# SiLU in one ScalarE step for the convolution blocks of the main half, their pieces stored from ScalarE's queue

### Which function is being tuned?

```python
h = _rmsnorm(x, norm_pre_mix)
proj = h @ w_in                       # q, k, v inputs (3072 channels), gate, a, b, u
xp = concat([conv_buf, qkv_in])
conv = sum(conv_w[j] * xp[:, j:j + L] for j in range(4))
qkv = silu(conv)                      # silu(x) = x * sigmoid(x)
q = _l2norm(q) * 128 ** -0.5;  k = _l2norm(k)
beta = sigmoid(b);  g = -exp(a_log) * softplus(a + dt_bias)
...                                   # chunked gated delta rule, decay = exp(gc_i - gc_j)
o_a = _rmsnorm(o_a, norm_gdn_out) * silu(gate)
...                                   # pooling, output projection, squared-ReLU MLP
```

### Which lines change?

All 120 blocks are marked `silu`. For the 72 blocks of the main half the taps are no longer halved; one ScalarE `Silu` writes the bf16 piece in place of Tanh and of VectorE's product; the store moves from SyncE's queue to ScalarE's. The cost model of `schedule` no longer counts VectorE's product for them, so the static order may shift. Gate blocks keep Tanh.

```diff
-            s.update(silu=(len(fb) < 48), c0=c0, n=n, r0=(c0 if half == 0 else 12 + c0), w=n + 3 + (16 if s["last"] else 0),
+            s.update(silu=True, c0=c0, n=n, r0=(c0 if half == 0 else 12 + c0), w=n + 3 + (16 if s["last"] else 0),
```

### Where does the old version spend its time?

How to read it: one execution, slowest core, us unless ns; L and a number is a source line. 1 busy time by engine, 2 the same in 40 slices (tenths; PEclk the granted TensorE clock), 3 DMA queues, 4 the chain that set the end, 5 groups by cost and what they waited for, 6 DMA issues and landing times.

```text
span 2030.9 us, 41865 instructions; the slowest of 8 cores (2009.9 to 2030.9 us)
## 1 busy us (share of the span) xinstructions
PE 1833.3 (90%) x14420; PEld 1240.5 (61%) x14420; DVE 997.2 (49%) x1949; ACT 661.3 (33%) x1426; POOL 570.8 (28%) x664
## 2 busy tenths in 40 slices
PE   4769888998887998869988999999999999999996
PEld 3546566675555676646655666666666666666554
DVE  4857677766776574662426142332414233231345
ACT  3535566664554544345433100101010100101031
POOL 5531565654446655332000020201111020100011
PEclk9889999999999998889999999999999999999887
DMA  9575334233333345342767656555655646454537
GB/s 223 179 146 97 61 75 87 56 67 69 79 76 80 60 96 132 67 84 54 169 132 162 104 94 115 86 123 79 124 88 100 109 84 115 76 103 73 95 51 140
DMA packets 152730, 203.55 MB, mean 100 GB/s; under 512 B 49840, under 2 KB 137136, under 8 KB 137520
## 3 DMA queue, kind: packets, MB, share of 16 engines
q0 software_dynamic: 19952, 112.79, 34.6%
q1 hardware_dynamic: 125664, 83.87, 15.6%
q10 hardware_dynamic: 6912, 4.20, 0.7%
HBM read 270.37 MB, written 38.27 MB: 152 GB/s over the span
## 4 chain that ended last, share of the span: by engine, by line
PE 74%; DVE 7%; DMA 6%; issue 5%; ACT 4%; POOL 2%; DVEq 0%; ACTq 0%; SPq 0%; another core or an unknown queue 0%; POOLq 0%
PE pb L1215 48%; PE pb L1071 14%; DMA arena<-xp 2%; DVE arena L1357 2%; PE pb L1175 2%; DMA arena<-xm 2%; PE pb L1173 2%; PE pb L1177 1%; PE pb L1049 1%; PE pb L1106 1%; DMA arena<-xr 1%; DVE arena L1378 1%; DVE arena L1542 1%; DMA arena<-sc_vT 1%; ACT arena L1861 0%
## 5 line engine op out<-in xcount | busy, mean ns | idle before, releaser
L1215 PE MATMUL pb<-hT,wbuf 128*128 128x347 bf16 (+1 forms) x3296 | 492.1, 312 | 0.0
L1215 PEld LDWEIGHTS pb<-hT,wbuf 128*128 128x128 bf16 x3296 | 322.9, 98 | 164.7
L1215 PE MATMUL pb<-arena,wbuf 128*128 128x347 bf16 (+3 forms) x2688 | 409.4, 314 | 0.0
L1071 PE MATMUL pb<-arena,wbuf 128*128 128x350 bf16 (+5 forms) x1920 | 345.1, 322 | 26.2 <-DVE arena L1357 16.1
L1215 PEld LDWEIGHTS pb<-arena,wbuf 128*128 128x128 bf16 x2688 | 263.8, 99 | 137.8
L1916 ACT ACTIVATE arena<-pb 128x347 bf16<-128x347 f32 (+1 forms) x192 | 88.0, 460 | 696.0 <-PE pb L1215 696.0
L1659 DVE TENSOR_TENSOR arena<-arena,pb 128x347 f32<-128x347 f32 (+2 forms) x320 | 166.3, 520 | 230.4 <-PE pb L1215 230.4
L1071 PEld LDWEIGHTS pb<-arena,wbuf 128*128 128x128 bf16 x1920 | 178.2, 100 | 118.2 <-issue 38.6
L1647 DVE TENSOR_TENSOR arena<-arena 128x347 bf16<-128x347 bf16 (+1 forms) x192 | 68.3, 363 | 350.7 <-ACT arena L1916 350.7
L1071 PE MATMUL pb<-hT,wbuf 128*128 128x344 bf16 (+2 forms) x928 | 154.0, 323 | 32.1 <-DVE arena L1357 23.5
L1973 POOL DMA_DIRECT2D wbuf<-w_units x65 | 37.7, 582 | 463.6 <-PE pb L1215 397.9
(11 more groups left out here) (265 smaller groups left out, 2290.0 us busy)
## 6 DMA issues: line engine op xcount, KB each, us to landing
wbuf<-w_units POOLq DMA_DIRECT2D x65, 1024.0 KB, 10.4
wbuf<-w_dunits POOLq DMA_DIRECT2D x28, 1024.0 KB, 10.3
arena<-xp SPq DMA_DIRECT2D x8, 1024.0 KB, 30.5
arena<-xm SPq DMA_DIRECT2D x8, 1024.0 KB, 39.2
hT<-st_gdn SPq DMA_DIRECT2D x16, 512.0 KB, 5.1
arena<-st_gdn SPq DMA_DIRECT2D x16, 512.0 KB, 4.8
o_gdn_s<-arena SPq DMA_DIRECT2D x16, 512.0 KB, 4.7
y_main<-arena POOLq DMA_DIRECT2D x8, 768.0 KB, 13.0
```

What stands on the lines that cost most here:

```text
L1071: ins = e.matmul(out=bk[:, 0:s["w"]], lhsT=weights(s["unit"])[0][:, kc * 256 + s["j"] * 128:kc * 256 + (s["j"] + 1) * 128], rhs=src[:, kc, ...
L1215: ins = e.matmul(out=pb[b["pb"]][:, 0:n], lhsT=w_[:, kc * cols + s["j"] * 128:kc * cols + (s["j"] + 1) * 128], rhs=r_[:, kc, c0:c0 + n], s ...
```

### What were the times without the change?

| what | number |
|---|---|
| time, median of 3 runs | 2028.48 us (2028.29 to 2072.76) |
| the profiled execution | 2032.47 us, span 2030.9 us on the slowest core |
| PE busy over the span | 1833.3 us, 90% |
| DVE / ACT busy over the span | 997.2 us, 49% / 661.3 us, 33% |
| 300 to 400 us: PE / DVE / ACT / POOL busy | 89.84 / 78.42 / 65.65 / 55.43 us of 100 |
| 500 to 600 us: PE / DVE / ACT / POOL busy | 86.91 / 77.86 / 52.09 / 49.44 us of 100 |
| Tanh of the main half's blocks (L1758) | 72, from 219.5 to 632.0 us |
| Exp of the lanes (L1834) | 32, from 211.3 to 915.9 us |

### Did it help?

Run time went up by 0.86%.

The kernel with the change takes 2050.11 us in the median of 10 runs (lowest 2041.18 us), the kernel before 2027.51 us in the median of 10 (lowest 2023.73 us). These medians hold runs in which a die ran at a lower clock, so the comparison goes by the ratio of the undisturbed runs. That ratio is 1.0086, 95% interval 1.0067 to 1.0105: 0.0086 * 2027.5 = 17.4 us slower, within 2%.

What follows compares the result with a forecast made beforehand. Between 215 and 635 us TensorE was taken to set the pace, fed by VectorE's and ScalarE's in-order queues. Loads 25 plus issues 8 less relief 11 made 22 us more: 2050 us, between 2024 and 2078 us.

Steps and rivals of the forecast that it cites:

- The main mechanism: ScalarE, 215 to 635 us: Exps between SiLUs force table loads, about 49 us, half of which reaches TensorE, 25 us.
- the product's term: VectorE at the blocks: dropping 72 products, 44.9 us busy, gives back about two thirds of TensorE's 16 us waits, 11 us.
- 38 loads, 49 us of ScalarE, half of it felt, 25 us: ScalarE, 215 to 635 us: nearly each of 21 Exps between SiLUs costs a load for Exp and one back.
- the forecast's 76 and 61: Predicted busy us per 100 in the stage: ScalarE from about 59 to about 76, VectorE from some 72 to 61.
- The loads stand ahead of evictions that TensorE needs: ScalarE's queue: loads precede evictions TensorE's static order needs soon, so half their time, 25 us, reaches TensorE.
- 72 store issues, 24 us, a third felt, 8 us: ScalarE's queue: 72 added store issues of 0.33 us each, a third of their time reaching TensorE.
- VectorE's relief, 11 us back: TensorE's waits for VectorE at the blocks, 16 us: without 72 products about two thirds come back.
- outside the stage nothing changes: Beyond the blocks' stage, 215 to 635 us, the prediction expected no change in time.
- The other side, 2010 us: Rival: ScalarE's idle time hides the loads; VectorE's relief takes 16 us of waits and some lane latency; no separate chance.

### Why was the prediction right?

The prediction was 2050 us, 22 us more; the ratio gives 17.4 us more (1.0086, interval 1.0067 to 1.0105), or 2045.9 us beside the 2028.48 us of before. The main mechanism was right; the product's term was too small and the static order had no term, and it was luck that these two cancel.

**The main cause is the reloading of ScalarE's function table between the blocks' SiLU and the delta rule's Exp.** With Tanh put in place of Silu in the same single step, and nothing else altered, the 36 extra loads of 1283 ns vanished and the ratio fell from 1.0086 to 0.9983: 20.9 us. In the static order of before, where Silu brings 40 loads, the same swap was worth 22 us (1.0067 against 0.9958). Each of the two numbers is good to some 6 us.

Point by point:

- *38 loads, 49 us of ScalarE, half of it felt, 25 us.* The trace has 36 more, 46.2 us, and ScalarE's busy time rose by 48.7 us, from 661.3 to 710.0 us. In the stage of the blocks, 215 to 655 us, ScalarE was busy for 68 us of 100 and VectorE for 62; the forecast's 76 and 61 counted the store issues as ScalarE's time, too. 20.9 of 46.2 us were felt, 45%; that half would be felt was an estimate without a row behind it. The count came from the number of Exps between 215 and 635 us, the price from the loads already there. The page "ScalarE: Activation LUTs" of the Trainium skill, in its section "Table sets: the hidden batching unit", has Exp and Tanh in one set; the 2 loads at the Exps before, against 20 now, agree.
- *The loads stand ahead of evictions that TensorE needs.* Shown where the two kernels of the same order are laid side by side: a lane eviction came 7.86 us after an earlier one with three loads between them, and 6.24 us after it without, and TensorE's wait for such evictions (line 1175 for line 1859) up to the last block was 9.8 against 3.4 us. Before the change that wait was 2.8 us. Nearly all of the loss from the loads is in that stage: in the mean of cores 4 to 7, whose granted clocks were alike (0.955 to 0.964), the lanes' first Exp starts at 216.9 us with Silu and 215.0 us with Tanh, the last block's function at 651.2 and 633.6 us, 17.6 us apart, the lanes' last Exp at 943.0 and 924.3 us, 18.7 us apart, and the spans end 19.2 us apart. (On core 3 the last block's function is 18.7 us apart, too, but its spans are 38.0 us apart: in the changed kernel's execution it had a granted clock of 0.950, with Tanh 0.960, and most of the rest came behind the last Exp.)
- *72 store issues, 24 us, a third felt, 8 us.* With the stores put back in SyncE's queue the ratio was 1.0048, 7.7 us less than with the change. The size was right, within some 6 us.
- *VectorE's relief, 11 us back.* This term was probably undersized. With Tanh in the one step and in the order of before, so without the extra loads, the dropped product and the moved stores together gained 8.5 us (0.9958, interval 0.9944 to 0.9971). If the stores cost 7.7 us there as well, the product alone is worth about 16 us, some 6 either way. That number is a difference and was not measured by itself. The forecast counted only VectorE's share of TensorE's waits at the blocks. TensorE's wait for the taps at them in fact fell only from 16.1 to 11.4 us, so most of a gain of 16 us would have come elsewhere; where was not found.
- *What was missing: the static order, and with it "outside the stage nothing changes".* The cost model that fixes the order no longer counts the product, and the forecast gave that no term. The new order alone, on the old Tanh and product, cost 7.3 us (1.0036, interval 1.0021 to 1.0051); with Tanh in the one step some 5 us, 5 either way (0.9983 against 0.9958); with Silu the 4 us between the two orders are inside the noise (1.0086 against 1.0067), and the order of before has 4 more loads there. The cost lies behind the 72 blocks: with the new order alone the last block's Tanh started 1.1 us later than before (642.6 against 641.5 us, mean of cores 0 to 3), the lanes' last Exp 10.2 us later (934.5 against 924.3 us). Which step of the lanes loses it there stays open.

Measured terms beside the forecast's 25 + 8 - 11 = 22: loads 20.9, issues 7.7, order 5, product -16. They add up to 17.6 us, but that is no check of them: the product's 16 and the order's 5 were worked out from the same ratios, so the sum must come back to the 17.4 us. The terms measured by a kernel of their own, beside the loads, are the issues and, with the product kept, the order. By these sizes the forecast came close because the product, too small by 5, and the order, left out, also 5, cancel each other, which is luck; the remaining 4 us are the loads.

The other side, 2010 us, would have needed idle time to hide the loads. It hid a little over half. What is left without loads is known: a ratio of 0.9983 (0.9962 to 1.0004), no clear gain even then, as order and issues eat most of the product's relief.

### What carries over to other kernels?

Count the switches between table sets in the order in which ScalarE runs its instructions, not in each loop by itself: a function that is cheaper by one VectorE pass here brought 36 loads, because another stream's Exp came between its uses. Such ScalarE time need be neither all felt nor all hidden: here, in a stage where TensorE was busy for 87 us of 100, it was 45%. To size it, swap in a function of the set that is already loaded. When an edit also feeds a model that fixes the program's order, run the new order alone, and look behind the stage that was edited: here the order cost 5 to 7 us, beside a net loss of 17 us, and behind the blocks.

### What did the runs show of the hardware that was not expected?

- The load at an Exp did not start until what the Exp waits for had come: at 348.48 us on core 3 it began after 1.34 us of idle time that ended with TensorE's line 1107, and the 19 such loads of the stage stood behind 29.0 us of idle time in which they could have been done. The loads at a SiLU stood behind only 0.3 us of idle time. So the loads at the Exps may be the dearer half; this was not tried apart.
- A switch cost its load and little more: load at 348.48 us for 1.28 us, Exp at 349.78 us; load at 350.83 us, SiLU at 352.13 us. The Trainium skill, "ScalarE: Activation LUTs", section "What ACT_TABLE_LOAD costs", has about 1283 ns for the load and about 1380 ns of drain with it. The 1283 ns agree; the drain doesn't show beside these loads, and the measurement decides. What is lost beside the load is the overlap: without a load the block's Tanh began 0.43 us after the start of the 0.54 us copy of line 1780 (342.09, 342.52 us), so that the two overlapped by 0.11 us; with one the load began only at that copy's end (350.27 + 0.55, 350.83 us).
